# Banded and selected attention: the scores of the pair two ahead are issued behind the value products in place of the head of the turn

## The chip, the cores and the metric

One Trainium2 chip, one core. The metric is the device time in microseconds of one execution of the whole kernel.

## What is computed

One transformer layer over 1024 tokens of width 1024, in float32: a norm, a projection into four mixers (selected attention A, mLSTM B, banded attention C, differential attention D), a gated sum of the four, and a mixture of 32 experts. The change lies in the mixers A and C, four heads of 64 each. A query block has 128 rows.

```python
# C: banded, 8 chunks of 64 back, with a bias by distance
logits = jnp.einsum('bcihd,bcphd->bhcip', qc, kb) * (d ** -0.5) + bias[:, None]
p = jax.nn.softmax(jnp.where(key_ok, logits, NEG_INF), axis=-1)
out = jnp.einsum('bhcip,bcphd->bcihd', p, vb)
# A: the same over the 256 keys that an index score selects for each query
# gates of the four mixers, from the same normed input h
gates = jax.nn.sigmoid(jnp.einsum('bsd,de->bse', h, w_gate)).reshape(b, s, N_BRANCH, d)
```

## The kernel before

The kernel is written engine by engine; every engine runs its own instruction stream in program order, and semaphores tie them. Its stages are `project`, `attend`, `mix`, `route`, `experts` and `combine`; each of the first three is a block of its own, at whose end all engines meet. The change is in `attend`.

`attend` works through 96 units (branch, query block b of 0 to 7, head h), first 32 of D, then 32 of C, then 32 of A (`NB` is 32, `NU` is 96). C and A go by pairs of heads, (b, 0) and (b, 2), so 32 turns of `pair` (L1545). A unit has up to b+1 key tiles of 128 (C at most 5), and its tiles are handled in groups of four: with 4 tiles or fewer a turn is short and has one group for each head, with more it is long and has two.

For one pair the path through the engines is this. TensorE makes the scores (`score`, L1446) into the PSUM banks 0 to 3. VectorE adds the mask, reduces and writes to `pbuf` (`masked`, L1365). ScalarE takes the exponential with its sum (`exp`, L1250). VectorE takes the reciprocal (`inverse`, L1385). ScalarE scales (`scale`, L1258). TensorE transposes the result (`turn`, L1537) into banks 4 and 5, ScalarE copies that to `pt` (`copy_group`, L1230), and TensorE multiplies it with the values (`weigh`, L1483) into bank 6. When all four heads of a block are there, VectorE copies bank 6 out (`norm`, L1324, the copy at L1329); `weigh` of the next block's first pair waits for that (`out_normed`).

Between these the gate projection is woven in (`gate`, L1511): in bursts of 24 matmuls of 512 columns, one burst a pair, cut into three parts of 8 (`part`). Every burst accumulates in bank 7. Its last matmul raises `gate_ready`, ScalarE copies the bank out (`gate_store`, L1221) and raises `gate_taken`, and the first matmul of the next burst waits for `gate_taken`. The first burst on a new weight tile also waits for VectorE's split of the weights (`split_low`, L155, `w_lo`).

The order of a turn on TensorE is written out by hand: scores of the pair two units ahead, 8 gate matmuls, the first transposes, the value products left waiting from the turn before, 8 gate matmuls, and in a long turn the second transposes and the value products of the first group; then the last 8 gate matmuls. ScalarE's order for a pair is: copies of the first transposes, the exponentials of the next pair, copies of the second transposes (long turns), the scalings of the next pair, the copy of the gate burst. VectorE's is: both `masked`, both `inverse`, `norm` (for h = 2), `split_low` (for h = 0), then a few steps of the selection of the largest index scores (`more`, L1391), which is work for A.

After unit (4, 0) of C, transposes of the finished branch D stand between two turns; after unit (2, 2) of D those of B.

Of the kernel before, what the change touches and what calls it, by code (L numbers as in the profile page):

```python
# [1022 lines left out]
def attend(nc, a, s):  # L1023
# [48 lines left out]
    NU = len(units)  # L1072

    def keys(kind, b):

        k0 = max(0, b - BAND // P + 1) if kind == "C" else 0
        return k0, b + 1 - k0

    def slots(u):
        return (0, 1) if units[u][0] == "D" else (u % 2,)  # L1080
# [4 lines left out]
    def before(u, of):  # L1085

        mine = set(of(u))
        return max((v for v in range(u) if mine & set(of(v))), default=None)
# [28 lines left out]
    def gates_before(u):  # L1117

        return BURST * u if u <= NB else BURST * NB + BURST // 2 * (u - NB)
# [28 lines left out]
    with nc.Block() as block:  # L1148
# [291 lines left out]
        def _(pe):  # L1440
# [5 lines left out]
            def score(first, count):  # L1446

                kind, b, h = units[first]
                k0, nk = keys(kind, b)
                if kind == "D" and (b, h) == (4, 0):  # L1450
                    pe.wait_ge(far_in, 64)
                if first == NB:
                    pe.wait_ge(c_in, 48)
                if first == 2 * NB:
                    pe.wait_ge(a_in, 48)
                places = [(u, r, slot) for u in range(first, first + count) for r, slot in enumerate(slots(u))]
                for c0 in range(0, nk * P, 512):
                    c1 = min(nk * P, c0 + 512)
                    for u, r, slot in places:
                        h, prev = units[u][2], before(u, slots)  # L1460
                        if c0 == 0 and prev is not None:
                            if units[prev][0] == "D":

                                pe.wait_ge(exp_done, n_exp[prev] + (r + 1 if kind == "D" else 2))
                            else:
                                pe.wait_ge(stats_ready, n_exp[prev + 1])
                        q, k, q0 = q_of[kind], k_of[kind], 0
                        if kind == "D":
                            row, rows = DI * (2 * (h % 2) + r), DI
                            if c0:  # L1470
                                q, k, q0, row = far_of["q"], far_of["k"], 512, (row + HD) % P
                        else:
                            row, rows = HD * (h % 2), HD
                        ins = nc.tensor.matmul(psum[:, 2 * slot + c0 // 512, 0:c1 - c0],
                                               q[row:row + rows, h // 2, b * P - q0:(b + 1) * P - q0],
                                               k[row:row + rows, h // 2, k0 * P + c0 - q0:k0 * P + c1 - q0],
                                               start=True, stop=True)
                        if c1 == nk * P:
                            ins.then_inc(scores_ready, 1)
# [3 lines left out]
            def weigh(i, m):  # L1483

                u, g0, ng, last = groups[i]
                kind, b, h = units[u]
                k0, nk = keys(kind, b)
                n = u // NH
                if kind != "D":

                    pe.wait_ge(pt_copied, i + 2)
                    if h == 0 and g0 == 0:
                        pe.wait_ge(out_normed, n)
                    for j in range(ng):
                        for r in range(2):
                            ins = nc.tensor.matmul(psum[HD * r:HD * r + HD, 6, h // 2 * P:(h // 2 + 1) * P],
                                                   values[kind][:, k0 + g0 + j, (h + r) * HD:(h + r + 1) * HD],
                                                   pt[(m + r) % 4][:, j * P:(j + 1) * P],
                                                   start=(g0 + j == 0), stop=(g0 + j == nk - 1))
                    ins.then_inc(pv_done, 2)  # L1500
                    return
                pe.wait_ge(pt_copied, i + 1)
                if h == 0 and g0 == 0 and n:
                    pe.wait_ge(out_normed, n)
                for j in range(ng):
                    ins = nc.tensor.matmul(psum[:, 6, h * HD:(h + 1) * HD], pt[m % 4][:, j * P:(j + 1) * P],
                                           values[kind][:, k0 + g0 + j, h * HD:(h + 1) * HD],
                                           start=(g0 + j == 0), stop=(g0 + j == nk - 1))
                ins.then_inc(pv_done, 1)

            def gate(first, count):  # L1511

                for g in range(first, first + count):
                    t, n = g // (2 * BURST), g % BURST
                    half, k, r = g // BURST % 2, n // 3, n % 3
                    if g % (2 * BURST) == 0:
                        pe.wait_ge(s.w_low_done, NTT + t + 1)
                    if n == 0 and g:
                        pe.wait_ge(gate_taken, g // BURST)
                    w, x = ((s.w_hi[t % 2], s.h_hi), (s.w_hi[t % 2], s.h_lo), (s.w_lo[t % 2], s.h_hi))[r]  # L1520
                    ins = nc.tensor.matmul(psum[:, 7, :], w[:, k, :], x[:, k, half * 512:(half + 1) * 512],  # L1521
                                           start=(n == 0), stop=(n == BURST - 1))
                    if n == BURST - 1:
                        ins.then_inc(s.gate_ready, 1)
# [5 lines left out]
            def weigh_waiting():  # L1530

                while waiting:
                    i = waiting.pop()
                    weigh(i, weighed[0])
                    weighed[0] += 1 if units[groups[i][0]][0] == "D" else 2

            def turn(i):  # L1537

                what, g0, ng, last = groups[i]
                for j in range(ng):  # L1540
                    ins = nc.tensor.transpose(psum[:, 4 + i % 2, j * P:(j + 1) * P],  # L1541
                                              pbuf[bufs(what)[0]][:, (g0 + j) * P:(g0 + j + 1) * P], s.ident[:, :])
                ins.then_inc(pt_ready, 1)

            def pair(i):  # L1545

                u = groups[i][0]
                part = BURST // 3
                if u + 2 < NU:
                    score(u + 2, 2)  # L1550
                gate(gates_before(u), part)
                for r in range(2):
                    pe.wait_ge(pt_copied, i + r - 1)
                    pe.wait_ge(scaled, u + r - NB + 1)
                    turn(i + r)
                weigh_waiting()
                gate(gates_before(u) + part, part)
                if not groups[i][3]:
                    for r in range(2):
                        pe.wait_ge(pt_copied, i + 2 + r - 1)  # L1560
                        turn(i + 2 + r)
                    waiting.append(i)
                    weigh_waiting()
                    i += 2
                waiting.append(i)
                gate(gates_before(u) + 2 * part, part)

            for i, (what, g0, ng, last) in enumerate(groups):
# [12 lines left out]
                if kind != "D":  # L1581
                    if g0 == 0 and h % 2 == 0:
                        pair(i)
                    continue
# [1242 lines left out]
```

## Time and profile before

| | us |
|---|---|
| median of 3 runs | 1808.58 |
| lowest, highest | 1807.21, 1811.46 |
| the profiled execution | 1811.49 |
| its span | 1809.6 |

| engine | busy us in the span | share |
|---|---|---|
| TensorE (PE) | 1712.2 | 95% |
| VectorE (DVE) | 1447.5 | 80% |
| ScalarE (ACT) | 940.6 | 52% |
| GpSimd (POOL) | 154.0 | 9% |

The attention of C and A takes the time from some 658 to 960 us. Times in the rows are in microseconds from the start of the span. In the timeline a row has the start, the duration, the engine, the line, the operation and its tiles, and how many instructions are merged in it; in brackets stands the idle time of the engine before it and what ended that. PEld are TensorE's weight loads. A matmul's record is longer than its distance to the next, as matmuls are pipelined, so starts are compared with starts.

### The profile page before, as it was taken

The page shows a single profiled execution, that of the slowest core. Times are in us where ns is not written, and L with a number is a line of the kernel's source. Part 1 is how long each engine was busy: PE and PEld are TensorE (multiplying, and loading weights), DVE is VectorE, ACT ScalarE, POOL GpSimd, SP SyncE. Part 2 cuts the span into 40 slices and gives each one's busy share as a digit, 9 for nine tenths or more (in the row PEclk, how much of TensorE's full clock was granted, in tenths as well). Part 3 has the DMA queues.
Part 4 walks back from the last instruction along what each step waited for, and adds up shares of the span by engine and source line. Part 5 has one row for each costly group of instructions (what it writes and reads, how often), then busy time and mean ns, then how long its engine had stood idle before and what let it go on. Part 6 is the DMA issues. An engine that isn't in the chain of part 4 may idle for free. (4 is left out here: it accounts for less than half of the span.)

```text
span 1809.6 us, 23971 instructions
## 1 busy us (share of the span) xinstructions
PE 1712.2 (95%) x8710; PEld 1298.0 (72%) x8710; DVE 1447.5 (80%) x2054; ACT 940.6 (52%) x1209; POOL 154.0 (9%) x131
## 2 busy tenths in 40 slices
PE   7999999999999999999999999969999999999990
PEld 6768887777777777777777778847777777777760
DVE  5587869989788978776537976679999998999986
ACT  6533121133344446554565541157777877777762
POOL 1100000000000000000000000021212122121103
PEclk9999999999999999999999999979999999999995
DMA  5202132122344322322314853289999999999957
GB/s 204 70 1 82 55 120 69 60 65 71 121 160 138 119 75 66 132 73 70 117 35 156 307 193 140 99 307 377 402 394 404 396 399 401 391 403 396 407 196 281
DMA packets 76750, 359.79 MB, mean 199 GB/s; under 512 B 8860, under 2 KB 11452, under 8 KB 50172
## 3 DMA queue, kind: packets, MB, share of 16 engines
q1 hardware_dynamic: 67084, 325.14, 48.4%
q0 software_dynamic: 5888, 20.97, 3.5%
q10 hardware_dynamic: 3696, 12.59, 1.8%
q8 instruction: 52, 0.85, 0.2%
q14 instruction: 30, 0.25, 0.0%
HBM read 301.63 MB, written 55.98 MB: 198 GB/s over the span
## 5 line engine op out<-in xcount | busy, mean ns | idle before, releaser
L2572 DVE TENSOR_TENSOR wa_lo<-wa,w_hi 128x2048 fp32r<-128x2048 f32 x127 | 287.5, 2285 | 11.0 <-ACT w_hi L2463 9.7
L2463 ACT ACTIVATE w_hi<-wa 128x2048 fp32r<-128x2048 f32 x126 | 241.1, 1916 | 62.9 <-PE psum L2396 36.3
L1521 PE MATMUL psum<-h_hi,w_hi 128*128 128x512 f32 x512 | 212.1, 414 | 4.1 <-DVE w_lo L158 2.1
L1521 PE MATMUL psum<-h_hi,w_lo 128*128 128x512 f32 x512 | 205.3, 401 | 0.0
L1521 PE MATMUL psum<-h_lo,w_hi 128*128 128x512 f32 x512 | 202.6, 396 | 0.0
L172 DVE MAX8 top<-sel 128x8 f32<-128x384 f32 (+5 forms) x192 | 171.4, 893 | 4.8
L170 DVE MATCH_REPLACE8 sel<-top,sel 128x384 f32<-128x384 f32 (+5 forms) x192 | 168.2, 876 | 0.0
L2580 DVE TENSOR_TENSOR wb_lo<-wd,w_hi 128x2048 fp32r<-128x2048 f32 x62 | 139.3, 2288 | 33.4 <-ACT w_hi L2473 33.4
L2364 PE MATMUL psum<-w_hi,xT_hi 128*96 128x512 f32 x508 | 162.6, 401 | 3.6 <-DVE xT_lo L2588 1.9
L2364 PE MATMUL psum<-wa_lo,xT_hi 128*96 128x512 f32 x512 | 160.1, 394 | 0.0
L2364 PE MATMUL psum<-w_hi,xT_lo 128*96 128x512 f32 x508 | 158.9, 394 | 0.0
L1521 PEld LDWEIGHTS psum<-h_hi,w_hi 128*128 128x128 f32 x512 | 96.6, 189 | 51.3 <-issue 21.4
L1243 ACT ACTIVATE pt<-psum 128x512 f32<-128x512 f32 (+3 forms) x144 | 61.3, 471 | 116.1 <-PE psum L1541 116.0
L2473 ACT ACTIVATE w_hi<-wd 128x2048 fp32r<-128x2048 f32 x62 | 117.5, 1913 | 1.7 <-PE psum L2364 0.5
L962 PE MATMUL psum<-h_hi,w_hi 128*128 128x512 f32 x288 | 117.5, 408 | 0.0
L1521 PEld LDWEIGHTS psum<-h_hi,w_lo 128*128 128x128 f32 x512 | 96.3, 188 | 25.1 <-issue 5.1
L962 PE MATMUL psum<-h_hi,w_lo 128*128 128x512 f32 x288 | 112.6, 391 | 0.0
L962 PE MATMUL psum<-h_lo,w_hi 128*128 128x512 f32 x288 | 112.3, 390 | 0.0
L1521 PEld LDWEIGHTS psum<-h_lo,w_hi 128*128 128x128 f32 x512 | 96.7, 189 | 19.7 <-issue 2.7
L2364 PEld LDWEIGHTS psum<-wa_lo,xT_hi 128*96 128x96 f32 x512 | 82.7, 162 | 35.7
L2364 PEld LDWEIGHTS psum<-w_hi,xT_lo 128*96 128x96 f32 x508 | 82.2, 162 | 35.5
L2364 PEld LDWEIGHTS psum<-w_hi,xT_hi 128*96 128x96 f32 x508 | 77.6, 163 | 31.1 <-DVE xT_lo L2588 2.2
(394 smaller groups left out, 3379.8 us busy)
## 6 DMA issues: line engine op xcount, KB each, us to landing
wa<-expert_up SPq DMA_DIRECT2D x128, 1024.0 KB, 10.4
wd<-expert_down SPq DMA_DIRECT2D x64, 1024.0 KB, 10.3
w<-w_gate SPq DMA_DIRECT2D x32, 512.0 KB, 4.2
gate_pre<-gate_out SPq DMA_DIRECT2D x64, 256.0 KB, 3.2
gate<-gate_pre SPq DMA_DIRECT2D x32, 512.0 KB, 6.1
ys<-yo ACTq DMA_DIRECT2D x31, 384.0 KB
w<-w_T SPq DMA_DIRECT2D x18, 512.0 KB, 3.7
ys<-zeros SPq DMA_DIRECT2D x7, 1152.0 KB, 5.9
```

What stands on the lines that cost most here:

```text
L170: link(nc.vector.match_replace(sc, top8[:, :], sc, TAKEN))
L172: link(nc.vector.max(top8[:, :], sc))
L962: ins = nc.tensor.matmul(psum[:, bank + h, :], w[:, k, :], x[:, k, h * 512:(h + 1) * 512], start=(k == 0 and r == 0), stop=(k == KC - 1 an ...
L1243: nc.scalar.activation(dst, src, ACT.Copy).then_inc(pt_copied, 1)
L1521: ins = nc.tensor.matmul(psum[:, 7, :], w[:, k, :], x[:, k, half * 512:(half + 1) * 512], start=(n == 0), stop=(n == BURST - 1))
L2364: ins = nc.tensor.matmul(psum[0:CAP, up_bank(i, j) + m, :], x[:, k, :], w[:, c, m, :], start=(k == 0 and x is xT_hi[j] and w is not wa_lo[ ...
L2463: nc.scalar.activation(hi_a(j, q, first).rearrange("p c m n -> p (c m n)"), wa[j][q][:, :, :, :].rearrange("p c m n -> p (c m n)"), ACT.Co ...
L2473: nc.scalar.activation(dst.rearrange("p f n -> p (f n)"), wb[j][q][:, :, :].rearrange("p f n -> p (f n)"), ACT.Copy).then_inc(b_high, 1)
L2572: nc.vector.tensor_tensor(wa_lo[j][q][:, :, :, :].rearrange("p c m n -> p (c m n)"), wa[j][q][:, :, :, :].rearrange("p c m n -> p (c m n)" ...
L2580: nc.vector.tensor_tensor(wb_lo[j][q][:, :, :].rearrange("p f n -> p (f n)"), wb[j][q][:, :, :].rearrange("p f n -> p (f n)"), high.rearra ...
```

## The change

The call of `score` for the pair two units ahead moves from the first place of the turn to the place behind `weigh_waiting()`, ahead of the second part of gate matmuls. Nothing is added or removed.

```diff
--- before.py
+++ after.py
@@ -1546,14 +1546,14 @@
 
                 u = groups[i][0]
                 part = BURST // 3
-                if u + 2 < NU:
-                    score(u + 2, 2)
                 gate(gates_before(u), part)
                 for r in range(2):
                     pe.wait_ge(pt_copied, i + r - 1)
                     pe.wait_ge(scaled, u + r - NB + 1)
                     turn(i + r)
                 weigh_waiting()
+                if u + 2 < NU:
+                    score(u + 2, 2)
                 gate(gates_before(u) + part, part)
                 if not groups[i][3]:
                     for r in range(2):
```

## Rows read from the trace of the kernel before

**Rows 1.** Busy time by engine (busy us, instructions; PEclk, DMA share, GB/s) in two stretches.
```profile
669.00:950.00 281.00, 277.59 (x1648) 201.27 (x1648) 183.01 (x343) 157.91 (x324) 0.00 (x0) 1.00 0.26 81
660.00:665.00 5.00, 3.44 (x12) 2.70 (x13) 4.90 (x8) 0.63 (x3) 0.00 (x0) 0.78 0.40 138
```

**Rows 2.** Waits of TensorE, 669 to 960 us (us in total, times, longest).
```profile
PE psum L1496 <- ACT pt L1243: 1.3, 4, 0.3
PE psum L1521 <- ACT gate_out L1226: 1.3, 3, 0.7
```

**Rows 3.** Timeline, head of a turn with scores (start us, us, engine, line, operation).
```profile
937.15 0.39 PE L1521 MATMUL psum<-h_hi,w_lo 128*128 128x512 f32 x1
...
937.47 0.30 PEld L1474 LDWEIGHTS psum<-k,q 64*128 64x128 f32 x4 [0.35 <-issue]
...
939.39 0.50 PE L1521 MATMUL psum<-h_hi,w_hi 128*128 128x512 f32 x1
```

**Rows 4.** Timeline, head of the last turn, which issues no scores.
```profile
948.78 0.39 PE L1521 MATMUL psum<-h_hi,w_lo 128*128 128x512 f32 x1
...
949.21 0.60 ACT L1226 ACTIVATE gate_out<-psum 128x512 f32<-128x512 f32 x1 [0.35 <-PE psum L1521]
...
949.86 0.50 PE L1521 MATMUL psum<-h_hi,w_hi 128*128 128x512 f32 x1 [0.69 <-ACT gate_out L1226]
```

**Rows 5.** Timeline, head of the first pair's turn.
```profile
661.56 0.50 PE L1521 MATMUL psum<-h_hi,w_hi 128*128 128x512 f32 x1 [2.06 <-DVE w_lo L158]
...
663.28 0.63 PE L1521 MATMUL psum<-h_hi,w_hi 128*128 128x512 f32 x1
```

**Rows 6.** Timeline, head of a turn whose scores have 128 columns.
```profile
799.33 0.49 PE L1474 MATMUL psum<-k,q 64*128 64x128 f32 x4
...
800.09 0.50 PE L1521 MATMUL psum<-h_hi,w_hi 128*128 128x512 f32 x1 [0.27 <-ACT gate_out L1226]
```

**Rows 7.** Timeline, handoffs between blocks in the turn of (4, 0), branch C.
```profile
730.05 1.09 PE L1496 MATMUL psum<-pt,v 128*64 128x128 f32 x16
731.07 0.50 PE L1521 MATMUL psum<-h_hi,w_lo 128*128 128x512 f32 x1
...
733.03 0.38 PE L1541 MATMUL psum<-ident,pbuf 128*128 128x128 f32 x2
733.34 1.10 PE L1496 MATMUL psum<-pt,v 128*64 128x128 f32 x16
```

**Rows 8.** Timeline, the chain behind scores of 640 columns and the norm, turn (5, 0).
```profile
752.17 0.82 DVE L1380 CUSTOM_DVE_ANT_0 pbuf<-psum,bias 128x640 f32<-128x640 f32 x1
...
752.78 0.44 PE L1496 MATMUL psum<-pt,v 128*64 128x128 f32 x4
...
753.15 0.50 PE L1521 MATMUL psum<-h_hi,w_lo 128*128 128x512 f32 x1
...
753.43 0.83 ACT L1255 ACTIVATE pbuf<-pbuf,stat 128x640 f32<-128x640 f32 x1
...
755.19 0.16 DVE L1389 RECIPROCAL stat<-sums 128x1 f32<-128x1 f32 x1 [0.64 <-ACT pbuf L1255]
755.27 0.41 DVE L1329 COPY q<-psum 128x256 f32<-128x256 f32 x1
...
755.82 1.09 PE L1496 MATMUL psum<-pt,v 128*64 128x128 f32 x16 [0.33 <-ACT pt L1243]
```

**Rows 9.** Timeline, the chain behind scores of 1024 columns, turn (7, 0), branch A.
```profile
939.49 1.23 DVE L1380 CUSTOM_DVE_ANT_0 pbuf<-psum,sel 128x1024 f32<-128x1024 f32 x1 [4.25 <-PE psum L1474]
...
942.94 1.15 ACT L1255 ACTIVATE pbuf<-pbuf,stat 128x1024 f32<-128x1024 f32 x1
...
945.07 1.04 PE L1541 MATMUL psum<-ident,pbuf 128*128 128x128 f32 x8
...
945.34 0.16 DVE L1389 RECIPROCAL stat<-sums 128x1 f32<-128x1 f32 x1 [0.96 <-ACT pbuf L1255]
...
946.67 2.19 ACT L1262 ACTIVATE pbuf<-pbuf,stat 128x1024 f32<-128x1024 f32 x2
```

## The prediction

> **What bounds the kernel now.** The profiled execution took 1811.5 us, of which 1809.6 us are the span. The change touches only the turns of the banded (C) and selected (A) attention, from 658 to 960 us. I looked first at the busy time by engine from 669 to 950 us [rows 1]: TensorE is busy for 277.6 of 281 us at the full clock (2.4 GHz), VectorE for 183 us, ScalarE for 158 us. TensorE is the bound, and the other two have room. So the question is how many of TensorE's microseconds the new order adds or takes away. Next the list of waits of TensorE for the same stretch [rows 2]: 1.3 us in all for the copies of the gate projection's bank, 1.3 us (four times) in front of a value product. Both are small, so something covers these two waits today. The instructions of single turns in order of time [rows 3 to 9] show that it is the position of the scores.
>
> **The head of a turn.** Each turn of a pair issues 24 gate matmuls (one burst) in three parts of 8; all bursts use PSUM bank 7. The first matmul of a burst waits until ScalarE has copied the burst before out of the bank. Today the scores stand between the two bursts: the last gate matmul starts at 937.15, the scores at 937.47 (0.32 later), the first of the next burst at 939.39 [rows 3]. The copy fits under them. The last turn has no scores to issue and shows what is left without them: last gate matmul 948.78, copy 949.21 to 949.81, next burst 949.86 [rows 4]. That is 1.08 us from start to start in place of 0.32: the scores' own time leaves the head, but 0.76 us of the wait for the copy comes out from under it. The change gives every turn this head.
>
> 31 turns issue scores. One follows the transposes of the finished D branch, which cover the copy (0). One is the first pair, whose first gate matmul waits for VectorE's w_lo until 661.56 anyway [rows 5]: its scores (0.49 us, as those of 128 columns in [rows 6]) lay inside that wait and now come behind it, +0.49. Two more have scores of 128 columns, too short to hide the copy: the burst behind already waits 0.27 us at 800.09 behind scores of 0.49 us [rows 6], so there the gap hardly grows and the 0.49 us of scores are new in the middle: +0.49 each. The other 27: 27 x 0.76 = 20.5. Heads together, 20.5 + 3 x 0.49: **+22.0 us**.
>
> **The new place of the scores.** Behind the value products they cost their own time, as before. One handoff changes: before, value products to gate and gate to scores; now, value products to scores. A block of 16 value instructions takes 1.02 us up to the next gate matmul (730.05 to 731.07), one of 4 takes 0.37 us (752.78 to 753.15) [rows 7, 8]; by that slope (0.054 us each) 0.15 us of each is handoff. The new handoff isn't in the trace. At best it costs nothing, -0.15 a turn; at worst the whole idle time that the weight load of the scores shows at 937.47, 0.35 us [rows 3], stands there in addition, +0.35. I take -0.07, because from transposes to value products, which also changes the tile shape, costs little: two transposes and the handoff take 0.31 us [rows 7]. 31 x -0.07 = **-2.2 us** (between -5 and +11).
>
> The Trainium skill (TensorE: Matmul & The Clock Gate, Step-by-step: what each phase is for) says that weight loads are pulled ahead of running matmuls where their row groups don't conflict. The scores load rows 0 to 63 and 64 to 127, and the value products in front of them use all 128, so by that rule the load would not be pulled ahead: an estimate from it and the 0.35 us of the trace is 31 x 0.42 = 13 us more than my sum. The trace agrees as far as the scores' load behind a gate matmul goes, which does stand idle for 0.35 us.
>
> **What then waits for the scores.** Moved with them is all that follows from them: VectorE's masked reductions, ScalarE's exponentials, VectorE's reciprocals, ScalarE's scaling. TensorE needs the scaled scores only in the next turn. Three other things are queued behind this chain, though, each in program order on its engine.
>
> (1) *The norm.* VectorE copies the finished block of outputs out of bank 6 (norm, L1329) behind the two reciprocals of the pair (b, 2). The value products of (b, 0), the first of the block, overwrite this bank and wait for it. For b of 4 and more (turns with over 4 key tiles) they are issued in the same turn as the scores of (b, 2), behind 8 gate matmuls and the second transposes. Today: second reciprocal 755.19, norm 755.27, value products 755.82 (0.63 behind the reciprocal) [rows 8], with a wait of 0.33 us in front of them: such a wait is paid four times already, 1.3 us [rows 2]. The trace puts it down to ScalarE's copy, which had long been done; the norm ended just before. After the change the chain starts only in mid turn. For 640 columns: masked 752.17 to second reciprocal 755.19 is 3.02 us, less 0.40 in which the exponential (753.43) was held by copies (it could start at 752.17 + 0.82 + 0.04): 2.62. With 0.10 from the scores' end to the reduction (939.39 to 939.49 [rows 3, 9]) and 0.63 behind the reciprocal: 3.35 us. TensorE gets there after 1.96 (731.07 to 733.03) + 0.31 = 2.27 us [rows 7]. It waits 1.08 us. For 1024 columns: 939.49 to 945.34 is 5.85, less 2.18 of holding (exponential at 942.94, possible at 940.76) is 3.67, + 0.73 = 4.40; TensorE gets there after the 1.96 of eight gate matmuls and eight transposes, some 0.97 (their record of 1.04, less the 0.07 by which the products overlap the record in [rows 7]): 2.93. It waits 1.47 us [rows 9]. Eight turns have this form: C with b of 4 to 7 (640 columns each, 4 x 1.08), A with b of 4 to 7 (1.08, then 1.20 and 1.33 between the ends, 1.47). Sum 9.4, less the 1.3 paid now: **+8.1 us**. Bounds: nothing, if the norm stays hidden; +14, if VectorE comes to the chain late with its selections.
>
> (2) *The copy of the burst* stands behind the two scalings on ScalarE. The chain of 1024 columns up to the end of the scalings is 939.49 to 948.86, less the 2.18: some 7.1 us; the burst's copy could start about 6.1 us behind the scores (1.96 for gates, 0.97 for transposes, 1.02 for products, 1.7 to the last gate matmul's start, 0.43 to the copy) [rows 4, 7, 9]. So the copy comes about 0.9 us late in the turn (6, 2), 0.4 before it and 0.2 in two turns with 640 columns and no second transposes; in the (b, 0) turns the wait of (1) has already made room. **+1.7 us** (0 to 5).
>
> (3) *split_low and the selections* on VectorE follow the same chain. Its whole load (183 of 281 us) [rows 1] leaves it free before the next scores, and the gate weights are needed a whole third part later. Nothing.
>
> SP's queue and the gate stores are passed by nothing: the moved block holds only matmuls. ScalarE gets the copies of the first transposes before the exponentials now, which helps it, not TensorE. Behind the attention stands a block boundary, so the later stages move as a whole.
>
> Sum: 22.0 - 2.2 + 8.1 + 1.7 = **+29.6 us**: 1841.1 us against the profiled execution, 1838.2 against the median of the runs (1808.6), which I give.
>
> **The rivals.**
> - *Only the head's wait* (0.15): VectorE's norm and the scalings stay hidden because a turn with the head's wait is longer. 22.0 - 2.2 = +20, 1828. Against it: the wait of the norm is in the middle of the turn, and a longer head doesn't help it.
> - *The clock falls* (0.09): TensorE now stands idle twice in long turns. After an idle of 2.06 us at 661.56 the granted clock fell to a mean of 0.78 for 660 to 665 us, which is part of the time at 1.2 GHz [rows 1], and a gate matmul's record grew from 0.39 to 0.63 us [rows 3, 5]; eight such are 1.9 us more. In the eight long turns that is +15 besides the forecast, 1853; in all 31 some +59. Against it: after the last turn's stall, of 0.69 us, the clock stayed.
> - *Faster* (0.03): ScalarE's copy of bank 7 is over before TensorE could begin the next burst, so the head costs nothing, and what remains is one handoff less: 31 x (0.15 + 0.09) = -7, 1801. The 0.09 is what gate to scores takes above the 0.23 between gate matmuls. It decides where the copy ends within 0.23 us of the last gate matmul's start; before 949.86 it ended 1.03 behind it [rows 4].
> - *Nothing to see* (0.03): the added idle time is taken up at the end of the stage, where TensorE waits for VectorE and ScalarE anyway (their work of the last pair is not moved). Against it: that wait starts only when TensorE's last products are done. 1808.6.
>
> The forecast has 0.70. The measurement of this kernel can tell about 0.2%. Range: from the head's wait alone with the best handoff (22.0 - 5 = +17, and 1.5 off for the spread of the runs) to the forecast with exposed weight loads (+13) or the slower clock in long turns (+15), and some 3 for the other upper bounds (+48): 1824 to 1857. Faster 0.03, within 0.2% 0.03, slower 0.94.
>
> **What would show it.** Right: waits of gate matmuls for gate_out rise from 1.3 us to about 20 (some 0.7 each, 28 or more of them), value products' waits from 1.3 to 9, in eight turns; 1.08 us between the last and first gate matmul of most turns; full clock throughout; the attention's stage some 30 us longer and nothing behind it. Wrong: waits of gate matmuls that stay at a few microseconds, or turns that are longer in the (b, 2) positions than in the (b, 0) ones, or half clock in rows of 5 us.

## The result, and the profile after

| | before | after |
|---|---|---|
| median (4 runs each) | 1809.03 | 1842.94 |
| lowest, highest | 1807.21, 1811.46 | 1841.40, 1845.80 |
| the profiled execution | 1811.49 | 1845.80 |
| its span | 1809.6 | 1843.9 |

The ratio is 1.0184, with a 95% interval of 1.0167 to 1.0201: the change makes the kernel 33.9 us slower by the medians, and 30 to 36 us by the interval. Forecast were 29.6 us, 1838.2 us, and a range of 1824 to 1857.

The same three questions go to the new trace as to the old one. First the busy time of the stretch that holds the turns (us from:to, length, busy us of PE, PEld, DVE, ACT and POOL with their instructions, granted clock, DMA share, GB/s), of the changed kernel; before it is [rows 1]:

```profile
669.00:985.00 316.00, 283.07 (x1666) 204.57 (x1665) 185.39 (x346) 161.14 (x330) 0.00 (x0) 1.00 0.22 73
660.00:665.00 5.00, 2.52 (x14) 2.11 (x13) 3.04 (x7) 1.99 (x7) 0.00 (x0) 0.91 0.46 156
```

TensorE's idle time in such a stretch was 3.4 us of 281 and is now 32.9 us of 316, with nearly the same work (1648 and 1666 matmuls) and the clock at its full 2.4 GHz throughout. VectorE and ScalarE are busy for about as long as before. So what came in is waiting, and neither work nor a slower clock. TensorE's list of waits for 669 to 1000 us of the changed kernel (us in total, times, longest) says for what; before it is [rows 2]:

```profile
PE psum L1521 <- ACT gate_out L1226: 23.0, 30, 1.4
PE psum L1496 <- DVE q L1329: 4.5, 4, 1.1
PE psum L1496 <- DVE yA L1329: 3.9, 3, 1.4
...
PE psum L1496 <- ACT pt L1243: 1.3, 1, 1.3
```

The waits for the copy of bank 7 went from 1.3 us in three places to 23.0 us in 30, those of value products from 1.3 to 9.7 us in eight. The turn (5, 0) of branch C of the changed kernel, in order of time (start, duration, engine, line, operation, idle time before it), shows both. Its second half is the answer to [rows 8]:

```profile
764.37 0.82 DVE L1380 CUSTOM_DVE_ANT_0 pbuf<-psum,bias 128x640 f32<-128x640 f32 x1 [1.76 <-PE psum L1474]
...
765.23 0.83 ACT L1255 ACTIVATE pbuf<-pbuf,stat 128x640 f32<-128x640 f32 x1 [1.96 <-DVE stat L1380]
...
766.14 0.38 PE L1541 MATMUL psum<-ident,pbuf 128*128 128x128 f32 x2
...
767.00 0.16 DVE L1389 RECIPROCAL stat<-sums 128x1 f32<-128x1 f32 x1 [0.65 <-ACT pbuf L1255]
767.08 0.41 DVE L1329 COPY q<-psum 128x256 f32<-128x256 f32 x1
...
767.63 1.09 PE L1496 MATMUL psum<-pt,v 128*64 128x128 f32 x16 [1.11 <-DVE q L1329]
...
770.38 0.39 PE L1521 MATMUL psum<-h_hi,w_lo 128*128 128x512 f32 x1
770.80 0.60 ACT L1226 ACTIVATE gate_out<-psum 128x512 f32<-128x512 f32 x1 [2.08 <-PE psum L1521]
...
771.45 0.50 PE L1521 MATMUL psum<-h_hi,w_hi 128*128 128x512 f32 x1 [0.69 <-ACT gate_out L1226]
```

From masked reduction to second reciprocal it is 2.63 us (764.37 to 767.00), and the value products start 0.63 behind that: TensorE, which was through with the transposes, stands for 1.11 us. At the end of the turn the gap from the last gate matmul of one burst to the first of the next is 1.07 us, the picture of [rows 4], which only the last turn showed before.

The head of the following turn, with the scores in their new place, is the answer to [rows 3] and [rows 7]:

```profile
774.37 0.44 PE L1496 MATMUL psum<-pt,v 128*64 128x128 f32 x4
774.74 0.30 PEld L1474 LDWEIGHTS psum<-k,q 64*128 64x128 f32 x4 [0.17 <-issue]
774.74 1.35 PE L1474 MATMUL psum<-k,q 64*128 64x512 f32 x8
...
776.02 0.50 PE L1521 MATMUL psum<-h_hi,w_lo 128*128 128x512 f32 x1
```

Four value instructions take 0.37 us up to the scores, exactly what they took up to a gate matmul in [rows 8] (752.78 to 753.15).

From these starts the time can be closed. The 32 turns, from the last gate matmul of the burst before them (657.85 before, 660.23 after) to that of their last burst, took 301.7 us before and 333.1 after: +31.4. The gaps between bursts sum to 52.6 us before, when they held the scores, and to 41.3 without them, -11.3. The scores in their new place, from their start to the next gate matmul, take 34.4 us. The value products wait 8.4 us more. These come to 31.5 us against the 31.4 measured, with nothing left for the handoffs from one block of matmuls to the next. Of the 34.3 us by which the two spans differ, 2.4 lie before 658 us, where the two kernels have the same instructions, and 0.5 behind the last turn. Most of these 2.4 us the traces explain. 0.8 us are there at 404 us, and they stay at 0.8 up to 474 us. The next turn of branch D takes 12.88 us in place of 11.31, and for the rest of D nothing is added. In that turn the granted clock is at its lower level, 1.2 GHz (0.50), in the changed kernel's trace and at the full level in the trace before (the stretch from 480 to 483 us, before and then after):

```profile
480.00:483.00 3.00, 3.00 (x16) 2.48 (x15) 2.93 (x6) 1.60 (x5) 0.00 (x0) 1.00 0.00 0
480.00:483.00 3.00, 3.00 (x9) 2.35 (x8) 2.89 (x7) 0.78 (x2) 0.00 (x0) 0.50 0.08 29
```

This isn't the change's doing. The traces of experiments 4, 6 and 8, which are edits of the kernel before, have the lower clock there too (0.57, 0.56 and 0.60), and that of experiment 5, an edit of the changed one, doesn't (1.00).

### The profile page after: what moved, and what is told of

It is laid out like the page before. It is cut to its first block and busy times, and to the rows that moved or that the text cites. A ratio compares the mean times of both kernels' runs of the same rounds, so it can differ in the third digit from the quotient of the medians.

```text
span 1843.9 us, 23971 instructions
## 1 busy us (share of the span) xinstructions
PE 1717.4 (93%) x8710; PEld 1300.8 (71%) x8710; DVE 1447.7 (79%) x2054; ACT 941.2 (51%) x1209; POOL 154.8 (8%) x131
```

## Experiments

The theory is that of the prediction: every head waits for ScalarE's copy of bank 7, which the scores had covered, and in eight long turns the value products wait for VectorE's norm, which stands behind the chain that the scores start. Rival 1: the scores cost more in their new place (weight loads, handoffs). Rival 2: VectorE or ScalarE comes late to the moved chain. All ratios are to the kernel before, on the same chip.

**1. The norm ahead of the chain.** Edit of the changed kernel, in VectorE's loop over the pairs of C and A:

```diff
             for u in range(NB, NU, 2):
+                if u > NB and u in norm_at:
+                    norm(norm_at[u])
                 masked(u)
                 masked(u + 1)
                 inverse(u)
                 inverse(u + 1)
-                if u in norm_at:
+                if u == NB and u in norm_at:
                     norm(norm_at[u])
```

> The changed kernel, with VectorE's norm (the copy of bank 6) put ahead of the masked reductions of the pair (b, 2) in branches C and A. Theory (two waits: the copy of bank 7 at each head, and the norm behind the moved chain in eight long turns): the 9.7 us of waits of value products go, the 23.0 us of waits for gate_out stay or grow by about 1 us; about 25 us slower than before, some 1834 us. Rival 1 (the scores themselves cost more behind the value products: weight loads, handoff): no change against the changed kernel, 1843. Rival 2 (VectorE comes to the chain late): the norm moved ahead delays the chain by 0.4 us and the time grows by up to 3 us.

Measured: 1835.25 us, 1.0132 (1.0115 to 1.0149), that is 24 us slower than before and by the ratios 9.4 us (0.52%) faster than the changed kernel. Its waits of TensorE, 660 to 1005 us (the two lines more in the code shift the numbers):

```profile
PE psum L1523 <- ACT gate_out L1226: 23.6, 30, 1.4
```

No value product waits any more, and the 32 turns take 323.6 us in place of 333.1. The norm's part is shown by taking it away, and it is not a price of the scores' place.

**2. The scores behind the first 8 gate matmuls.** Edit of the changed kernel:

```diff
                 gate(gates_before(u), part)
+                if u + 2 < NU:
+                    score(u + 2, 2)
                 for r in range(2):
...
                 weigh_waiting()
-                if u + 2 < NU:
-                    score(u + 2, 2)
                 gate(gates_before(u) + part, part)
```

> The scores stand behind the first 8 gate matmuls of a turn, ahead of the transposes. Theory of the two waits: the head has the same wait for bank 7 (23 us in all), the norm's chain starts about 2 us earlier against the value products and is hidden (waits of value products under 2 us); 23 to 26 us slower than before, some 1834 us. Rival 1 (it is the place behind the value products that costs): within 4 us of before, some 1811 us.

Measured: 1838.61 us, 1.0151 (1.0135 to 1.0166), 27 us slower than before. Its waits:

```profile
PE psum L1521 <- ACT gate_out L1226: 22.0, 30, 0.8
...
PE psum L1496 <- ACT pt L1243: 1.3, 4, 0.3
```

The head's wait is there in full, though the scores are nowhere near the value products; so it belongs to the empty head, and rival 1 is out. The norm's waits are those of before. The time is 1 to 4 us above what I expected. In the trace a short turn takes 7.9 to 10.0 us in this kernel, against 7.7 to 9.8 in the changed one, 0.12 to 0.18 more in each. The number of blocks in a turn is the same, but their neighbours are not. From the last gate matmul to the scores it is 0.32 us, where it was 0.23 to the transposes, and eight transposes behind scores take 1.02 us up to the value products, behind gate matmuls 0.97.

**3. The first gate matmuls behind the scores as well.** Edit of the changed kernel; a turn is then transposes, value products, scores, and 16 gate matmuls in one piece:

```diff
-                gate(gates_before(u), part)
                 for r in range(2):
...
                 if u + 2 < NU:
                     score(u + 2, 2)
+                gate(gates_before(u), part)
                 gate(gates_before(u) + part, part)
```

> The changed kernel, with the first 8 gate matmuls also moved, to right behind the scores, so that transposes, value products and scores stand between two bursts. Theory of the two waits: bank 7 is copied under transposes, value products and scores (waits for gate_out about 0), and 8 more gate matmuls (1.8 us) stand between the scores and the value products that wait for the norm, so that these waits go too; a block of gates less per turn saves some 0.2 us in 31 turns: 3 to 9 us faster than before, 1800 to 1806 us. Rival 1 (the scores cost more behind the value products): at least 10 us slower than before. Rival 2 (VectorE or the scalings late): the transposes at the head wait for the scalings, in the turns with 1024 columns first, up to 1 us each in four turns.

Measured: 1800.98 us, 0.9947 (0.9933 to 0.9960): faster than both kernels, by 9.6 us (0.5%) against the one before. That is a little more than the 3 to 9 us expected. No turn waits for bank 7 or for the norm. All that TensorE waits for from 660 to 950 us is:

```profile
PE psum L1541 <- ACT pbuf L1262: 1.0, 1, 1.0
PE psum L1521 <- DVE w_lo L158: 0.4, 1, 0.4
PE psum L1576 <- ACT k L1243: 0.3, 1, 0.3
PE psum L1541 <- ACT k L1243: 0.2, 1, 0.2
```

The copy of the bank now runs under the transposes, as in this stretch of the same kernel:

```profile
748.41 0.40 PE L1521 MATMUL psum<-h_hi,w_lo 128*128 128x512 f32 x1
...
748.64 1.03 PE L1541 MATMUL psum<-ident,pbuf 128*128 128x128 f32 x8
...
748.84 0.60 ACT L1226 ACTIVATE gate_out<-psum 128x512 f32<-128x512 f32 x1 [1.32 <-PE psum L1521]
...
749.98 1.35 PE L1474 MATMUL psum<-k,q 64*128 64x512 f32 x8
...
751.26 0.50 PE L1521 MATMUL psum<-h_hi,w_hi 128*128 128x512 f32 x1
```

The scores stand where the change put them, behind the value products, and the kernel is faster than before. Rival 2 shows once, in the very first turn: its transposes wait 1.0 us for the scalings.

**4. The norm ahead of the chain in the kernel before.** The same edit as in 1, made in the kernel before.

> The kernel before, with VectorE's norm ahead of the masked reductions in C and A. Theory: the four waits of 0.33 us in front of value products, put down to ScalarE's copy, are the norm's; they go, 1.3 us or less faster than before (within the noise, 1808), and TensorE's list of waits shows no wait of value products. Rival (the copy to pt is what they wait for): the four waits stay.

Measured: 1810.95 us, 0.9996 (0.9986 to 1.0007), no difference. The four waits of value products [rows 2] are gone from the list of the stretch of the turns, though, which leaves

```profile
PE psum L1523 <- ACT gate_out L1226: 2.2, 3, 1.6
...
PE psum L1578 <- ACT k L1243: 0.2, 1, 0.2
```

and the wait for w_lo in the first turn. The trace had put them down to ScalarE's copy to pt, which this edit doesn't touch. They were the norm's. The 32 turns are 1.0 us shorter by it (300.7 in place of 301.7). The head of the last turn gave back part of what was won, as its wait grew from 0.7 to 1.6 us; why it grew stays open.

**5. and 6. Bank 7 copied twice.** Edit of the changed kernel (5) and of the one before (6):

```diff
             def gate_store(k):
...
+                if k >= NB:
+                    link(nc.scalar.activation(gate_out[k % 2][:, :], psum[:, 7, :], ACT.Copy))
                 nc.scalar.activation(gate_out[k % 2][:, :], psum[:, 7, :], ACT.Copy).then_inc(gate_taken, 1)
```

> The changed kernel, with ScalarE copying bank 7 twice, one copy after the other (0.60 us more, and a semaphore), from the first burst of branch C on. Theory (each head waits for this copy): 30 heads x some 0.66 us, about 19 to 20 us slower than the changed kernel, some 1862 us, and waits for gate_out of about 42 us. Rival (the head's cost is a fixed one of the handoff or the clock, and ScalarE has room): within 4 us of the changed kernel.

> The kernel before, with the same second copy. Theory: scores between the bursts cover it in part: the gap from the last to the first gate matmul must be at least 1.08 + 0.66 = 1.74 us, and is 1.08 to 1.17 us in 10 turns, 1.38 in 4, 1.60 in 9, 1.81 and more in the rest; 6.0 + 1.4 + 1.3 + 0.7 for the last turn, 9 us slower than before, half of what it costs in the changed kernel. Rival (ScalarE is late as a whole): 20 us or more.

Measured: 1862.44 us, 1.0283 (1.0263 to 1.0302) on the changed kernel, 18 us slower than it by the ratios, where 19 to 20 were expected; in the traces the 32 turns are 20.6 us longer. On the one before 1821.39 us, 1.0055 (1.0036 to 1.0074), 10 us. The waits of the two, the changed kernel's first:

```profile
PE psum L1523 <- ACT gate_out L1228: 41.9, 30, 2.0
```

```profile
PE psum L1523 <- ACT gate_out L1228: 9.4, 15, 1.3
```

The same 32 copies of 0.60 us cost nearly their whole length after the change (18.9 us of waits more for 30 heads) and half of it before. ScalarE has the room for them in both; what differs is whether work of TensorE stands over the copy.

**7. The scores moved in the turns of (b, 2) only.**

```diff
+                if u + 2 < NU and u % NH == 0:
+                    score(u + 2, 2)
                 gate(gates_before(u), part)
...
                 weigh_waiting()
-                if u + 2 < NU:
+                if u + 2 < NU and u % NH:
                     score(u + 2, 2)
```

> The scores are moved only in the turns of the pairs (b, 2), 15 of the 31; in the turns of (b, 0) they stay at the head. Theory: 13 heads x 0.76 to 0.85, 0.5 for the one with 128 columns, about 1 for late scalings, nothing for the norm, whose waits stay at 1.3 us: 12 us slower than before, some 1822 us. The other half of the turns then holds 22 us of the 34. Rival (every moved block of scores costs the same): 17 us, 1827.

Measured: 1823.64 us, 1.0068 (1.0049 to 1.0087), 12.3 us slower than before: the expected size, and below the 17 us of equal shares. Its waits:

```profile
PE psum L1521 <- ACT gate_out L1226: 10.7, 16, 0.7
...
PE psum L1496 <- ACT pt L1243: 1.3, 4, 0.3
PE psum L1496 <- DVE q L1329: 1.0, 1, 1.0
```

The last line I hadn't expected: one turn waits 1.0 us for the norm though its own scores stand at the head. It is (4, 0) of C. Every turn of (b, 0) here stands behind one with moved scores, but only this one waits so. Its trace shows VectorE late from the turn before:

```profile
730.99 1.35 PE L1474 MATMUL psum<-k,q 64*128 64x512 f32 x8
...
735.08 1.21 DVE L170 MATCH_REPLACE8 sel<-top,sel 128x1024 f32<-128x1024 f32 x1
736.32 0.82 DVE L1380 CUSTOM_DVE_ANT_0 pbuf<-psum,bias 128x640 f32<-128x640 f32 x1
...
739.04 0.40 DVE L1329 COPY q<-psum 128x256 f32<-128x256 f32 x1
...
739.59 0.66 PE L1496 MATMUL psum<-pt,v 128*64 128x128 f32 x8 [1.03 <-DVE q L1329]
```

The scores are through at 732.3, but VectorE is busy with the split of the weights and the selections from 730.04 on and begins with them only at 736.32, 5.3 us behind their start. In the trace before it was 3.9 us (725.84 to 729.73). No run takes this lateness away, so the cause is read from the trace and not shown by an experiment.

**8. The kernel before with the first gate matmuls moved.** The scores stay at the head; a turn is scores, transposes, value products, and 16 gate matmuls in one piece:

```diff
                 if u + 2 < NU:
                     score(u + 2, 2)
-                gate(gates_before(u), part)
                 for r in range(2):
...
                 weigh_waiting()
+                gate(gates_before(u), part)
                 gate(gates_before(u) + part, part)
```

> The kernel before, with only the first 8 gate matmuls moved behind the value products; the scores stay at the head, so a turn is scores, transposes, value products, 16 gate matmuls and so on. Theory (the gain of the kernel with both moved comes from the gates, which are in one block less and have bank 7 copied under other work, not from the place of the scores): 6 to 10 us faster than before, within 3 us of the kernel with both moved. Rival (scores behind the value products are themselves worth something once the copy is covered): about as before, 1808 to 1811.

Measured: 1803.49 us, 0.9960 (0.9945 to 0.9974), 7.2 us faster than before. Most of the gain of experiment 3 is thus the joined gates'. The intervals of 3 and 8 overlap; in the traces the 32 turns take 291.4 us in 3 and 294.9 in 8 (301.7 before), 9.71 against 9.84 us in a turn of the middle of C (9.92 before). So with the copy covered, the place behind the value products looks worth some 0.1 us a turn, which the timings don't settle.

## Why the prediction was right

The direction, the two waits and their sizes came out as argued. Step by step, with what the traces measured:

- *The head's gap of 1.08 us in place of 0.32* held in every turn but the first and the one behind the transposes, and the last turn was the right row to take it from. Without the late copies of the next point the heads cost 22.1 us; forecast were 22.0. That the sum is so close is in part luck, as two errors in it cancel. In the heads of the turns (b, 0), where a burst begins on a new weight tile, the gap is 1.17 us and not 1.08, which makes 0.85 us and not 0.76 in twelve of them, +1.1. At these heads TensorE has a second wait to pass, for w_lo; that this is what takes the 0.09 us is argued, not shown. Against that, four turns with scores of 256 columns cost 0.63 us each and not 0.76, as the copy already bound their gap before (1.08 and 1.17 us with the scores in it), the three with 128 columns 0.42 and not 0.49, and the turn behind the transposes got 0.2 shorter in its head where nothing was forecast: -0.9 together.
- *The late copy behind the scalings*, forecast at 1.7 us, measured 1.0: 0.15 us in each of the two turns ahead of 640 columns, 0.12 and 0.57 in those ahead of 896 and 1024. Heads and scalings together: 23.7 forecast, 23.1 measured (34.4 - 11.3).
- *The norm*, forecast at +8.1 us in eight turns: +8.4. The single waits are 1.12, 1.11, 1.12, 1.12, 1.12, 1.26, 1.39 and 1.43 us, against 1.08 (five times), 1.20, 1.33 and 1.47. Here it paid to read which semaphore the code waits for: the trace named another one.
- *The handoff* is the term that was mis-sized: I took -0.07 us a turn, -2.2 in all, and it is 0. The step that failed is the likeness to the handoff from transposes to value products. What follows the value products makes no difference: 0.37 us to a gate matmul, 0.37 us to the scores. The forecast of 29.6 us lacked 1.8 of the 31.4 measured in the turns: about 2.2 of the handoff and 0.3 of the norm, less the 0.6 by which heads and scalings came out lower.
- *The weight load.* The idle time of the weight loads ahead of the scores is 0.17 us behind value products, and was 0.35 behind gate matmuls [rows 3]. The rule of the Trainium skill that I had weighed against this (TensorE: Matmul & The Clock Gate, Step-by-step: what each phase is for: loads are pulled ahead where the row groups don't conflict, or where they go to the background weight buffer) would have made it dearer than my sum, if the row groups were what counts here. The trace shows no such price, and by experiment 8 against 3 there is none either. Which of the page's two cases holds here no run shows.
- *Only the head's wait*, the first rival, is what experiment 1 is: 24 us, with the norm's order changed. As the kernel stands, the norm counts.
- *The clock.* With 23 us of waits in pieces of 0.7 to 1.4 us the granted clock was 1.00 from 669 to 985 us. In the turns of C and A it fell only where it had fallen before, in the first one, behind the wait for w_lo of 2.1 us before and 2.5 after (0.76 for 661 to 668 us in both traces).
- *Faster* failed at its condition, as the copy ended 1 us behind the last gate matmul. Experiment 3 meets the condition in another way, and there the time is 0.5% below that of before.

The 31.4 us of the turns and the 33.9 us of the medians differ by 2.5. That is inside the ratio's interval (30 to 36 us). In the profiled executions 2.4 us of the difference arose ahead of 658 us, before anything in the program differs, and 1.6 of them are the turn of branch D at the lower clock. Whether the other executions of the two kernels differ in the same way no trace shows.

## What to carry to other kernels

Work that stands between two accumulations in one bank may be there by accident and still be what hides the copy out of the bank: before moving it, find a turn that lacks it and read the gap there. When a step moves, list what stands behind its consumers in program order on the other engines (here a norm behind two reciprocals), for these move too, and it is often they that are late. And if the moved block must go, move the boundary between the bursts along with it: eight matmuls more, in the same direction, turned 34 us lost into 10 us won.

## What the runs showed of the hardware

- A wait costs more than its idle time in the list: 0.69 us of waiting for bank 7 stands for a distance of 1.07 us between two matmuls that otherwise start 0.23 us apart, so 0.84 us.
- TensorE stood idle 30 times for 0.7 to 1.4 us and eight times for 1.1 to 1.4 us within 310 us and kept its full clock. Around 480 us the same instructions ran at the lower clock in eight of the ten traces and at the full one in two, behind idle times of only 0.25 and 0.20 us. That cost 1.6 us, which a comparison of two single executions would put down to the change.
- Four value products take the same 0.37 us to the next block whether that uses all rows of the array or half of them.
- One piece of 16 gate matmuls in place of two of 8 made a turn shorter by more than its waits: a turn of C that had none takes 9.84 us in experiment 8 against 9.92 before (from 758.56 us on). With the scores behind the value products as well (experiment 3) it takes 9.71.
